# The low part of a split weight chunk: an accumulating DMA in place of a VectorE subtraction

**Profiler page.** The page is one execution under the profiler, slowest core; times in us unless marked ns, Lnnn a source line. Parts: engine busy times, 40 slices in busy tenths (PEclk is TensorE's granted clock), DMA queues, the critical chain, the costliest instruction groups (busy, mean ns, idle before and its releaser), DMA issues.

```text
span 1178.0 us, 25284 instructions
## 1 busy us (share of the span) xinstructions
PE 1169.3 (99%) x10438; PEld 1127.2 (96%) x10438; DVE 850.6 (72%) x1462; ACT 594.4 (50%) x1088; POOL 21.1 (2%) x50
## 2 busy tenths in 40 slices
PE   9999999999999999999999999999999999999998
PEld 8999999999999999999999999999999999999998
DVE  7766676889898764445686776868798888876443
ACT  6333346565655543335456565556766565562221
POOL 0000000000000000000000000000000000000000
PEclk9999999999999999999999999999999999999999
DMA  8455535675545454454567766659544645546541
GB/s 221 134 162 154 177 113 156 192 206 168 153 152 160 154 171 146 147 183 151 171 207 197 218 172 190 201 150 252 147 144 150 190 145 171 158 131 187 136 118 40
DMA packets 285943, 193.67 MB, mean 164 GB/s; under 512 B 40433, under 2 KB 282153, under 8 KB 284678
## 3 DMA queue, kind: packets, MB, share of 16 engines
q1 hardware_dynamic: 282636, 137.04, 43.0%
q0 software_dynamic: 1792, 54.43, 12.5%
q10 hardware_dynamic: 1402, 0.61, 0.2%
HBM read 184.52 MB, written 64.16 MB: 211 GB/s over the span
## 4 chain that ended last, share of the span: by engine, by line
PE 88%; DVE 7%; ACT 2%; issue 2%; DMA 1%; SPq 0%; DVEq 0%; ACTq 0%
PE acc L2361 17%; PE acc L2379 16%; PE acc L2383 8%; PE acc L2380 8%; PE acc L2381 8%; PE acc L2382 8%; PE M L2562 7%; PE N L2562 5%; PE acc L2417 3%; DVE wl L1520 1%; PE N L2348 1%; PE N L2709 1%; PE M L2417 1%; DVE u L2158 1%; PE M L2348 1%
## 5 line engine op out<-in xcount | busy, mean ns | idle before, releaser
L1007 ACT ACTIVATE wh<-wraw 128x1024 fp32r<-128x1024 f32 (+1 forms) x147 | 150.8, 1026 | 251.1 <-PE acc L2383 148.4
L1520 DVE TENSOR_TENSOR wl<-wraw,wh 128x1024 fp32r<-128x1024 f32 (+1 forms) x147 | 174.5, 1187 | 83.3 <-ACT wh L1007 74.8
L2379 PE MATMUL acc<-h_both,wh 128*128 128x512 f32 x576 | 218.8, 380 | 1.4 <-DVE wl L1520 1.0
L2361 PE MATMUL acc<-h_both,wh 128*128 128x256 f32 (+2 forms) x1152 | 178.1, 277 | 0.6 <-DVEq L2092 0.5
L2383 PE MATMUL acc<-h_both,wl 128*128 128x264 f32 x576 | 160.2, 278 | 0.0
L2380 PE MATMUL acc<-h_both,wh 128*128 128x264 f32 x576 | 159.1, 276 | 0.0
L2381 PE MATMUL acc<-h_both,wh 128*128 128x264 f32 x576 | 159.1, 276 | 0.0
L2382 PE MATMUL acc<-h_both,wl 128*128 128x256 f32 x576 | 157.1, 273 | 0.0
L2361 PEld LDWEIGHTS acc<-h_both,wh 128*128 128x128 f32 x1152 | 152.1, 191 | 1.9 <-DVEq L2092 1.3
L2379 PE MATMUL acc<-y_both,wh 128*128 128x512 f32 x356 | 135.3, 380 | 0.0
L2381 PEld LDWEIGHTS acc<-h_both,wh 128*128 128x128 f32 x576 | 108.9, 189 | 15.3
(11 more groups left out here) (351 smaller groups left out, 2535.8 us busy)
## 6 DMA issues: line engine op xcount, KB each, us to landing
out_dram<-in_cache_kv_d_dram POOLq DMA_DIRECT2D x24, 1364.0 KB, 6.4
wraw<-in_ffn_w_gate_dram SPq DMA_DIRECT2D x44, 512.0 KB, 4.2
wraw<-in_attn_w_qkv_dram SPq DMA_DIRECT2D x36, 512.0 KB, 3.9
out_dram<-in_cache_kv_d_dram POOLq DMA_DIRECT2D x8, 2044.0 KB, 8.3
wraw<-in_ffn_w_up_dram SPq DMA_DIRECT2D x28, 512.0 KB, 5.7
wraw<-in_ffn_w_down_dram SPq DMA_DIRECT2D x32, 448.0 KB, 3.7
wraw<-in_sc_w_in_dram SPq DMA_DIRECT2D x23, 512.0 KB, 3.8
big<-in_ffn_w_up_dram SPq DMA_DIRECT2D x16, 512.0 KB, 7.0
```

What stands on the lines that cost most here:

```text
L1007: nc.scalar.activation(wh[c % 2][:, 0:k], wraw[:, c % 4, 0:k], ACT.Copy).then_inc(hi_done, 1)
L1520: V.tensor_tensor(wl[c % 2][:, 0:k], wraw[:, c % 4, 0:k], wh[c % 2][:, 0:k].bitcast(F32), ALU.subtract).then_inc(split_done, 1)
L2361: ins = T.matmul(pair_bank(dst, b, cut), w[c % 2][:, k, :], paired(a[:, k0 + k], b, cut), start=(first and k == 0 and n == 0), stop=(last ...
L2379: T.matmul(wide, h[:, k, :], wide_pairs(both[:, :, k0 + k]), start=start, stop=False)
```

**Starting point.**

| | before |
|---|---|
| median of three runs | 1180.44 us |
| profiled execution: time, span | 1180.11 us, 1178.0 us |
| TensorE (PE) busy | 1169.3 us, 99% |
| VectorE (DVE) busy | 850.6 us, 72% |
| ScalarE (ACT) busy | 594.4 us, 50% |
| GpSimd (POOL) busy | 21.1 us, 2% |
| mean DMA rate | 164 GB/s |
| granted TensorE clock | 1.0 throughout |

**Reference program.**

```python
def convffn(h, hist, w_gate, w_up, conv_w, conv_b, w_down):
    gconv, new_hist = causal_dwconv(h @ w_gate, hist, conv_w)   # (520 rows x 1024) @ (1024 x 2816)
    return (jax.nn.silu(gconv + conv_b) * (h @ w_up)) @ w_down, new_hist
```

**Modification.** ScalarE now writes, after the high part of chunk 2, minus that high part into `third_low`. GpSimd's queue then issues a DMA from the raw weights to `third_low` that adds what it brings onto what is there. TensorE waits for that DMA (`low_added`) before chunk 2, and VectorE's subtraction of chunk 2 is gone. The load that overwrites the raw chunk also waits for the DMA. On GpSimd's queue the cache copies and the new DMAs are put in an order that follows TensorE's progress. Since `split_done` now counts one chunk fewer per paired round, every wait on it goes through a new function `split`, which subtracts the chunks that were passed over.

```diff
@@ class Stage / class Gated
+    def split(self, it, c):
+        return self.chunk(it, c) - self.skipped
...
+    def split(self, it, c):
+        past = sum(b in PAIRED for b in range(it)) + (it in PAIRED and c > 2)
+        return self.chunk(it, c) - self.layer * len(PAIRED) - past
@@ sync: gate_up
-                            sp.wait_ge(split_done, gu.chunk(b, 4 if b in PAIRED and s >= 2 else s) + 5)
+                            sp.wait_ge(split_done, gu.split(b, 4 if b in PAIRED and s >= 2 else s) + 5)
+                            if b in PAIRED and s == 2:
+                                sp.wait_ge(low_added, 16 * (paired_done(layer, b) + 1))
@@ gpsimd
+            def low_parts(layer, first, last):
+                for it in range(first, last):
+                    pool.wait_ge(low_begun, paired_done(layer, it) + 1)
+                    pool.dma_start(third_low.rearrange("p k n -> p (k n)"),
+                                   up_raw(it, 0).rearrange("p k n -> p (k n)"), accum_op=ALU.add).then_inc(low_added, 16)
+
+            def copies_at(gu, layer, old):
+                done = PAIRED[0]
+                for b, n in old:
+                    at = used(b * 24 + (8 + 5 * n))
+                    begun = sum(gu.chunk(it, 0) < at for it in PAIRED)
+                    low_parts(layer, done, PAIRED[0] + begun)
+                    done = PAIRED[0] + begun
+                    pool.wait_ge(chunk_used, at)
+                    copy(b, *pieces[n])
+                low_parts(layer, done, PAIRED[-1] + 1)
@@ scalar: unit_hi
                     nc.scalar.activation(hi[:, 0:n], raw[:, 0:n], ACT.Copy).then_inc(hi_done, 1)
+                    if c == 2:
+                        nc.scalar.activation(ring_lo(c), raw, ACT.Copy, scale=-1.0).then_inc(low_begun, 1)
@@ vector: paired_gates
-                    unit_lo(it, 2)
@@ tensor: paired_ups
-                    split(2)
+                    pe.wait_ge(low_added, 16 * (i + 1))
                     block_product(a, 2, 0, h_both, 0, 0).then_inc(part_done, 1)
```

More of the change, by code:

```diff
@@ L105, with __init__ @@
 class Stage:
-    def __init__(self, chunk0, tile0, loads0, per_body, iters, tiles_per_body):
+    def __init__(self, chunk0, tile0, loads0, skipped, per_body, iters, tiles_per_body):
+        self.skipped = skipped
         self.chunk0, self.tile0, self.loads0 = chunk0, tile0, list(loads0)
@@ L416, in build @@
         snap = sem("snap")
+        low_begun = sem("low_begun")
+        low_added = sem("low_added")
         gx_ready = sem("gx_ready")
@@ L427, in build @@
                                        (9 * NP_, 1, 9 * NP_), (8, 1, 8), (4, FK // 2, 4), (12, 2, 4)):
-            stages.append(Gated(*at, len(stages) // 4) if iters == FK // 2 else Stage(*at, per_body, iters, tiles))
+            skipped = (len(stages) + 1) // 4 * len(PAIRED)
+            stages.append(Gated(*at, len(stages) // 4) if iters == FK // 2 else
+                          Stage(*at, skipped, per_body, iters, tiles))
             at = stages[-1].end()
@@ L517, in build, with paired_done, up_raw @@
         WO_FREED = (None, None, None, 0, 1, 3, 4, 5)
+        def paired_done(layer, it):
+            return layer * len(PAIRED) + sum(b in PAIRED for b in range(it))
+        def up_raw(it, s):
+            return wraw_aside[:, s] if it in ASIDE else wraw[:, 2 + s]
         block = ctx.enter_context(nc.Block())
@@ L524, in load @@
             def load(st, it, c, w, k0, k1, col):
-                g = st.chunk(it, c)
-                sp.wait_ge(split_done, g + 1)
+                sp.wait_ge(split_done, st.split(it, c) + 1)
                 sp.dma_start(wraw[:, c % 4, 0:k1 - k0, :], w[:, k0:k1, bass.ds(col, P)]) \
@@ L579, in gate_up @@
                             b = before[-1]
-                            sp.wait_ge(split_done, gu.chunk(b, 4 if b in PAIRED and s >= 2 else s) + 5)
+                            sp.wait_ge(split_done, gu.split(b, 4 if b in PAIRED and s >= 2 else s) + 5)
+                            if b in PAIRED and s == 2:
+                                sp.wait_ge(low_added, 16 * (paired_done(layer, b) + 1))
                         elif it == 0:
-                            sp.wait_ge(split_done, gu.chunk(0, s) + 1)
+                            sp.wait_ge(split_done, gu.split(0, s) + 1)
                         elif layer:
@@ L860, in used @@
                 return n + 4 * len(PAIRED)
[L862 to L865, removed]
+            def low_parts(layer, first, last):
[13 more added lines that the diff above has]
+                low_parts(layer, done, PAIRED[-1] + 1)
+            for b, n in ((0, 0), (0, 1), (0, 2), (0, 3), (0, 4), (1, 0)):
+                pool.wait_ge(chunk_used, used(b * 24 + (8 + 5 * n)))
+                copy(b, *pieces[n])
+            copies_at(S_GU0, 0, ((1, 1), (1, 2), (1, 3), (1, 4), (2, 0), (2, 1), (2, 2), (2, 3), (2, 4)))
+            for n in range(5):
+                pool.wait_ge(chunk_used, used(3 * 24 + (8 + 5 * n)))
+                copy(3, *pieces[n])
             for n, c in enumerate((3, 7, 13, 16, 21, 24, 31, 33, 43, 48)):
@@ L869, in _ @@
                 copy(4 + n // 5, *pieces[n % 5])
[L870 to L873, removed]
+            copies_at(S_GU1, 1, ((6, 0), (6, 1), (6, 2), (6, 3), (6, 4), (7, 0), (7, 1), (7, 2)))
+            for n in (3, 4):
+                pool.wait_ge(chunk_used, used(7 * 24 + (8 + 5 * n)))
+                copy(7, *pieces[n])
             pool.wait_ge(copied, 16 * NS * 5)
@@ L963, in body_kept @@
             return IN_WIDE + sum(2 if b in PAIRED else 4 for b in range(it))
-        def paired_done(layer, it):
-            return layer * len(PAIRED) + sum(b in PAIRED for b in range(it))
         SPLIT_AT = {it: (it - 3,) for it in range(3, 9)}
@@ L976, in ring_lo @@
             return (wl[0], wl[1], third_low, wl[0], wl[1], third_low)[c]
-        def up_raw(it, s):
-            return wraw_aside[:, s] if it in ASIDE else wraw[:, 2 + s]
         def ring_raw(it, c):
@@ L2351, in products @@
                          dst=None):
-                g = st.chunk(it, c)
                 dst = acc[:, par] if dst is None else dst
-                pe.wait_ge(split_done, g + 5)
+                pe.wait_ge(split_done, st.split(it, c) + 5)
                 for k in range(nk):
@@ L2528, in _ @@
                 free_acc(S_OUT, 0, c)
-                pe.wait_ge(split_done, S_OUT.chunk(0, c) + 5)
+                pe.wait_ge(split_done, S_OUT.split(0, c) + 5)
                 for k in range(known):
@@ L2574, in split @@
                     def split(c):
-                        pe.wait_ge(split_done, gu.chunk(it, c) + 5)
+                        pe.wait_ge(split_done, gu.split(it, c) + 5)
                     pe.wait_ge(acc_free, gu.tile(it, 0) + 2)
-                    split(2)
+                    pe.wait_ge(low_added, 16 * (i + 1))
                     block_product(a, 2, 0, h_both, 0, 0).then_inc(part_done, 1)
@@ L2902, in gate_step @@
                     free_acc(S_GU1, 0, 0, 1)
-                    pe.wait_ge(split_done, S_GU1.chunk(0, 0) + 5)
+                    pe.wait_ge(split_done, S_GU1.split(0, 0) + 5)
                 ins = k_step(acc[:, 0], 0, k, hh, hl, k == 0, k == DK - 1, CUT)
@@ L2910, in up_step @@
                     pe.wait_ge(x_ready, 2 + (3 * DK + 1))
-                    pe.wait_ge(split_done, S_GU1.chunk(0, 1) + 5)
+                    pe.wait_ge(split_done, S_GU1.split(0, 1) + 5)
                 ins = k_step(acc[:, 1], 1, k, hh, hl, k == 0, k == DK - 1)
@@ L2939, in _ @@
             pe.wait_ge(x_ready, 4 * DK)
-            pe.wait_ge(split_done, S_GU1.chunk(0, 2) + 5)
+            pe.wait_ge(split_done, S_GU1.split(0, 2) + 5)
             for k in range(DK):
@@ L2946, in _ @@
             pe.wait_ge(ms_ready, 2 * 3 + 2)
-            pe.wait_ge(split_done, S_GU1.chunk(0, 3) + 5)
+            pe.wait_ge(split_done, S_GU1.split(0, 3) + 5)
             for k in range(DK):
@@ L2971, in _ @@
             k0, k1 = DN_CUT[2]
-            pe.wait_ge(split_done, S_DN1.chunk(1, 11) + 5)
+            pe.wait_ge(split_done, S_DN1.split(1, 11) + 5)
             for b in (1, 0):
```

**Outcome.** New time over old: 1.0095, so slower.

With the change the kernel took 1190.85 us (median of five runs, 1188.16 to 1194.19) against 1180.26 us before: a ratio of 1.0095 with a 95% interval of 1.0079 to 1.0111. The change costs 10.6 us. The execution that was profiled is the longest of the five, 1194.19 us with a span of 1192.4 us, so the losses in its trace add up to about 14 us and not to 10.6.

What follows compares the result with a forecast made beforehand. TensorE was taken to bound the kernel, busy 1169.3 of 1178.0 us; VectorE's saving gives hardly anything, and 16 stalls of 0.35 us add 5.6 us: 1186 us, range 1179 to 1210.

Steps and rivals of the forecast that it cites:

- taking work off VectorE gains next to nothing: VectorE's 16 lost subtractions of 1.22 us (19.5 us in all) lie off TensorE's path, giving back perhaps a microsecond.
- the landing against a lead of about 8.3 us decides: Paired rounds: the transfer must land before TensorE wants the low part of chunk 2, about 8.3 us later.
- its estimate of 10 us as the upper end: Loaded rounds: the added transfer takes up to 10 us, so stalls of 0 to 1.7 us per round, 0 to 27 in all.
- the weight loads beside the transfer lengthen it: The transfer starts beside the next round's weight loads, where an up load took up to 7.0 us at the median.
- the size of the typical stall: TensorE's wait for the transfer in each of 16 rounds: a third of a microsecond, 16 x 0.35 = 5.6 us.
- The strongest way to the other side: Transfer lands within 8.3 us everywhere, earlier VectorE saves TensorE small waits: 1179 us; within 0.2% was given 0.40.

**Why the prediction was right, and what it mis-sized.**

**The forecast (slower, 1186 us, 1179 to 1210) held: 1190.85 us, a ratio of 1.0095 (1.0079 to 1.0111).** The range was wide, from no loss to one of 30 us, and the loss was 10.6 us where 5.6 were forecast. The main cause is that the transfer which makes the low part can land after TensorE wants it. In the profiled execution TensorE stood for 10.3 us in six of the 16 paired rounds, waiting for that transfer and nothing else. When three of the next round's four weight loads waited until it had landed, everything else kept, its median landing fell from 7.9 to 4.8 us, the waits to 0.8 us, and the kernel took 1179.68 us against 1180.31 us for the kernel before (ratio 0.9993, 0.9984 to 1.0003).

**That taking work off VectorE gains next to nothing: right.** TensorE is busy for 1169.3 of 1178.0 us, and VectorE's subtraction was done by 253.45 for a chunk wanted at 259.95. VectorE lost 17.5 us of busy time (850.6 to 833.1); the run just told, which has this saving and hardly a stall, is level with the kernel before. ScalarE's 16 us more (594.4 to 610.5) didn't lie on the path either: the same run has all 16 extra copies. With the subtraction put back in the even rounds, eight transfers and eight extra copies cost about 1.2 us (1181.16 us).

**That the landing against a lead of about 8.3 us decides: right in the mechanism.** Ten of the 16 transfers landed in 7.0 to 8.1 us, in time. Four of 8.6 to 10.2 us overran the lead of 8.3 us, by up to 2 us; the other two, of 8.3 and 7.9 us, were late because their lead was shorter. The forecast had put the stall at 0 to 1.7 us per round from the neighbouring rows, 4.7 us for a copy on the same queue and 7.0 us for a load beside it; its estimate of 10 us as the upper end, a guess from two rows of other transfers, was measured as 10.2; that it came so near is partly luck. The 7.0 us is the median of the loads into one of two buffers, issued in even rounds; the round at 250 us that it was set beside is an odd one, whose loads go into the other buffer and took 5.7 us at the median. In the profiled execution the stalls came in even rounds alone; why the transfers of these land later (7.9 to 10.2 us against 7.0 to 7.8) was not isolated.

**That the weight loads beside the transfer lengthen it: right, and it is most of the excess.** The whole transfer lands in 4.4 us when it is nearly alone, and holding three loads back took 3.1 us off its median. The slowing goes both ways: the up loads issued in even rounds went from 7.0 to 9.9 us at the median, and were back at 7.3 us with VectorE's subtraction put back in those rounds. The Trainium skill gives a reason in its page "DMA: Bandwidth & Descriptors", in the section "Issuing engines are not separate DMA queues": DMAs run on the same 16 engines and interleave, whichever engine issued them. The traces agree, in both directions; that it is the engines, and not the memory behind them, no run here shows by itself.

**The step that failed is the size of the typical stall.** The sum took a third of a microsecond in each of 16 rounds, 5.6 us. Measured were 10.3 us of stalls in one execution, 0.64 us per round (nothing in ten rounds, 0.43 to 3.12 us in six), and 10.6 us in the median time. Two things were missing, the first of which is worth about half of the loss:

- The lead of 8.3 us was read from one round, the second paired one of a layer, and taken for all. The first paired round of a layer has only 6.05 and 4.96 us; ScalarE comes to the chunk late there, behind a conversion of sums of h. These two rounds held 2.36 + 3.12 = 5.5 us of the stalls; with VectorE's subtraction put back in them alone the kernel took 1185.15 us, 5.7 us less.
- The sum had no term for the granted clock. In the profiled execution, after a stall of 2.36 us in one round and of 1.99 us two rounds later it was 0.59 to 0.86 in windows of 2.5 to 5 us, a mixture of its levels of 1.2 and 2.4 GHz; products of 275 ns took 422 ns, and TensorE was busy 4.4 us longer (1173.7 against 1169.3) for the same 10438 instructions, 3.4 us of it in these windows. With 10.3 us of stalls that makes 14.7 us, near the 14.4 us by which that execution's span grew. It is the longest of the five: its mean granted clock was 0.997, that of the other four 0.999 or 1.0, so the 10.6 us in the median holds little of this. The stalls of 3.12 us and 1.57 us in the same trace were not followed by such a fall (the clock stayed at 1.00), so the cost of a stall isn't its length alone; what picks the ones that are was not tried.

**The strongest way to the other side** was that the transfer lands within 8.3 us everywhere and the time comes to 1179 us. It didn't happen as the change was made, but it is nearly what the run with three loads held back shows (1179.68 us).

**What to carry to other kernels.**

Work that moves from an engine with idle time to a DMA trades a fixed duration (here 1.22 us, always) for a landing that depends on what else is moving (4.4 us nearly alone, 7.0 to 10.2 us here). Before such a move, take the time between the earliest issue and the first use from every round, the first of each stage above all, and compare it with landings measured in the busiest stretch. Where the lead is too short, look at the other transfers before shortening this one: here holding back three loads that aren't needed until a round later took 3.1 us off the median landing, halving the transfer 1.3 us.

**What the runs showed of the hardware.**

- An accumulating transfer of 512 KB between two buffers on the chip landed in 4.4 us at the least, no longer than the 4.5 us median of a 508 KB copy from HBM to HBM on the same queue, though it adds to what is there. Its issue held GpSimd for 0.88 us, against 0.49 us for a cache copy.
- Half of its bytes shortened the landing by 1.3 us only (7.9 to 6.6 us at the median) as long as the weight loads ran beside it; holding back three of those loads shortened it by 3.1 us (7.9 to 4.8) with all its bytes.
- In one trace, two of six stalls of TensorE (2.36 and 1.99 us, in a kernel that keeps it 98% busy) were followed by some 3 us at half the granted clock (0.50 in the 1 us windows from 244 to 247 us), and a matmul of 275 ns took 422 ns there. Behind the stall of 3.12 us, and behind one of 2.58 us in the run with the up loads held back, the clock stayed at 1.00.
